# Gate and up tiles of a feed-forward block by Strassen's seven block products, on one Trainium2 core

### Which function is being tuned?

```python
D_FF = 2816

def swiglu(x, w_gu, w_down):
    gate, up = jnp.split(x @ w_gu, 2, axis=-1)
    return (jax.nn.silu(gate) * up) @ w_down

...
    h = h + 0.5 * rmsnorm_2(swiglu(rmsnorm_2(h, norm_g[0]), ffn1_gu, ffn1_down), norm_g[1])
...
    h = h + 0.5 * rmsnorm_2(swiglu(rmsnorm_2(h, norm_g[4]), ffn2_gu, ffn2_down), norm_g[5])
```

### What was edited?

For pairs 4 to 19 of each of the four gate-up stages, the block matrix of two output tiles by two halves of the features times two halves of the features by two halves of the tokens is computed as seven block products instead of eight (Strassen's scheme in Winograd's form). Each product takes four blocks of 128 features, 256 tokens and three matmuls. GpSimd forms four sums of weight blocks for each unit, ScalarE rounds them, VectorE takes their remainders; VectorE and ScalarE form four sums of x once a stage. Each product accumulates in its own half of a PSUM bank (a pair holds four banks), and VectorE adds the products to gate and up. In these pairs GpSimd makes the low part of two blocks of a unit, VectorE that of four. The input of down is kept whole, and is rounded from the third-last pair on. The loads and GpSimd's loops over rounds of three units are unrolled where a round has such units. PSUM banks are given out by tables instead of a ring, with waits for each bank's earlier owner. The blocks of the 16 pairs are laid out in another order in the stream.

```diff
@@ -54,6 +54,10 @@
 LB_FLOOR = 1e-30
 PLE_T = PLE // P
 
+SUM_PAIRS = tuple(range(4, 20))
+A11, A12, A22, A21 = (slice(n, n + 2) for n in (0, 2, 4, 6))
+S1, S2, S3, S4 = (slice(n, n + 2) for n in (0, 2, 4, 6))
+ACT_OVER_SUMS = 16
 
 D_FOUR = 512
...
@@ -265,8 +273,18 @@
         sq_sum = at("sq_sum", CONST + 13 * KB, [SEQ])
         tmp = [at(f"tmp{i}", DYN + 88 * KB + 2 * KB * i, [SEQ]) for i in range(3)]
         SM = DYN + 94 * KB
-        act_hi = at("act_hi", DYN, [FT, SEQ], F32R)
-        act_lo = at("act_lo", DYN + 44 * KB, [FT, SEQ], F32R)
+        act_raw = at("act_raw", DYN, [FT, SEQ])
+        act_lo = at("act_lo", DYN, [FT, SEQ], F32R)
+        act_hi = [at("act_hi", DYN + 44 * KB, [ACT_OVER_SUMS, SEQ], F32R),
+                  at("act_hi_late", 64 * KB, [FT - ACT_OVER_SUMS, SEQ], F32R)]
+        x_whole = at("x_whole", DYN + 28 * KB, [KT, SEQ])
+        x_sums = at("x_sums", DYN + 44 * KB, [4, KT // 2, HALF])
+        x_sums_lo = at("x_sums_lo", DYN + 44 * KB, [4, KT // 2, HALF], F32R)
+        x_sums_hi = at("x_sums_hi", DYN + 60 * KB, [4, KT // 2, HALF], F32R)
+        w_sums = at("w_sums", DYN + 76 * KB, [SLOTS, UNIT, P])
+        w_sums_lo = at("w_sums_lo", DYN + 76 * KB, [SLOTS, UNIT, P], F32R)
+        w_sums_hi = at("w_sums_hi", 36 * KB, [SLOTS, UNIT, P], F32R)
+        merged = at("merged", DYN + 90 * KB, [6, HALF])
 
...
@@ -455,8 +500,19 @@
                 while split[0] < upto:
                     u = split[0]
                     pool.wait_ge(unit_high, u + 1 - WHOLE_UNITS)
-                    low_part(u % SLOTS).then_inc(unit_split, 1)
+                    (sum_part(u) if u in sum_units else low_part(u % SLOTS)).then_inc(unit_split, 1)
                     split[0] += 1
+
+            def sum_part(u):
+
+                w, s, i = raw[:, u % SLOTS], w_sums[:, u % SLOTS], u % SLOTS
+                pool.tensor_tensor(s[:, S1], w[:, A22], w[:, A21], ALU.add).then_inc(*done("w_added", (u, 1)))
+                pool.tensor_tensor(s[:, S3], w[:, A11], w[:, A21], ALU.subtract)
+                pool.wait_ge(*after("w_added", (u, 1)))
+                pool.tensor_tensor(s[:, S2], s[:, S1], w[:, A11], ALU.subtract).then_inc(*done("w_added", (u, 2)))
+                pool.tensor_tensor(wlo[:, i, A22], w[:, A22], whi[:, i, A22].bitcast(F32), ALU.subtract)
+                pool.wait_ge(*after("w_added", (u, 2)))
+                return pool.tensor_tensor(s[:, S4], w[:, A12], s[:, S2], ALU.subtract)
 
             def own_terms(g):
...
@@ -547,9 +602,20 @@
                     if u >= WHOLE_UNITS + SLOTS:
 
                         act.wait_ge(*after("product", ("unit", u - SLOTS)))
-                    act.activation(whi[:, u % SLOTS], raw[:, u % SLOTS], ACT.Copy)\
+                    used = slice(0, 6 if u in sum_units else UNIT)
+                    act.activation(whi[:, u % SLOTS, used], raw[:, u % SLOTS, used], ACT.Copy)\
                         .then_inc(*done("unit_high", ("unit", u)))
                     cast[0] += 1
+
+            summed = [WHOLE_UNITS]
+
+            def sum_highs(upto):
+
+                for u in range(summed[0], upto):
+                    if u in sum_units:
+                        act.wait_ge(unit_split, u + 1 - WHOLE_UNITS)
+                        act.activation(w_sums_hi[:, u % SLOTS], w_sums[:, u % SLOTS], ACT.Copy).then_inc(*done("sum_high", u))
+                summed[0] = max(summed[0], upto)
 
             def tile_ready(stage, m, k):
 
@@ -599,6 +665,8 @@
                         act.activation(xhi[:, k], h[:, k], ACT.Copy, scale=gain[:, k:k + 1])\
                             .then_inc(*done("x_high", (q, k)))
                     squares("h_sq", q, k, h[:, k])
+                    if q[1] in (0, 2):
+                        act.activation(x_whole[:, k], h[:, k], ACT.Copy, scale=gain[:, k:k + 1]).then_inc(*done("x_whole", (q, k)))
 
             def log_and_exp():
 
@@ -1064,14 +1132,39 @@
                     high_parts(units_to(q) + SLOTS + 4)
                     if s in (0, 2):
                         gu = ("gu", layer, s // 2)
+                        for n in range(4):
+                            act.wait_ge(*after("x_summed", (q, n)))
+                            act.activation(x_sums_hi[:, n], x_sums[:, n], ACT.Copy).then_inc(*done("x_sum_high", (q, n)))
+
+                        def act_highs(ks):
+
+                            for k in ks:
+                                act.wait_ge(*after("act_formed", (q, k)))
+                                act.activation(hi_of(k), act_raw[:, k], ACT.Copy).then_inc(*done("act_high", (q, k)))
+
                         for j in range(FT):
+                            own = units_to(q) + 2 * j
+                            high_parts(own + SLOTS + 1)
+                            sum_highs(own + SLOTS)
+                            if j in SUM_PAIRS:
+                                act.wait_ge(*after("product", ("first_sum", q, j)))
+                                if j > SUM_PAIRS[0]:
+                                    act.wait_ge(*after("merged", (q, SUM_PAIRS[SUM_PAIRS.index(j) - 1], 2)))
+                                act.activation(merged[:, 0], bank[acc_of[first_tile[gu] + 2 * j]][:, 0:HALF], ACT.Copy)\
+                                    .then_inc(*done("first_copied", (q, j)))
+                            if j == FT - 1:
+                                act_highs(range(8, 12))
                             tile_ready(gu, 2 * j + 1, KT)
+                            high_parts(own + SLOTS + 2)
+                            sum_highs(own + SLOTS + 1)
                             act.wait_ge(*after("gate_scaled", (q, j)))
                             act.activation(tmp[0][:], tmp[0][:], ACT.Silu).then_inc(*done("silu", (q, j)))
-                            act.wait_ge(*after("act_formed", (q, j)))
-                            act.activation(act_hi[:, j], tmp[1][:], ACT.Copy).then_inc(*done("act_high", (q, j)))
-                            if j == 0:
-                                high_parts(units_to(q) + SLOTS + 5)
+                            if j == FT - 3:
+                                act_highs(range(4))
+                            elif j == FT - 2:
+                                act_highs(range(4, 8))
+                        high_parts(units_to(q) + 2 * FT + SLOTS)
+                        act_highs(range(12, FT))
                         y_out(("down", layer, s // 2), q, FT, y_over_x)
                     elif s == 1:
 
@@ -1854,25 +1947,101 @@
                         boundary(before, y, q, gains(before[0], 2 * before[1] + 1), gains(layer, 2 * s))
                     if s == 1:
                         hgrn_clear(layer)
+                    if s in (0, 2):
+                        x_parts = x_whole[:, :, :].rearrange("p (g i) (e t) -> p i e g t", i=2, e=2)
+                        for n, (x_i, x_e, less) in enumerate(((0, 1, x_parts[:, 0, 0]), (1, 1, x_parts[:, 0, 1]),
+                                                              (1, 1, x_sums[:, 0]), (1, 0, x_sums[:, 2]))):
+                            if n == 0:
+                                v.wait_ge(*after("x_whole", (q, KT - 1)))
+                            elif n >= 2:
+                                v.wait_ge(*after("x_summed", (q, (0, 2)[n - 2])))
+                            v.tensor_tensor(x_sums[:, n], x_parts[:, x_i, x_e], less, ALU.subtract)\
+                                .then_inc(*done("x_summed", (q, n)))
                     v.wait_ge(*after("inverse", ("pre", q)))
                     if s in (0, 2):
                         gu = ("gu", layer, s // 2)
+                        own = first_block[gu] // UNIT
+
+                        def whole_low(u):
+
+                            if u in sum_units:
+                                i = u % SLOTS
+                                v.wait_ge(*after("unit_high", ("unit", u)))
+                                v.tensor_tensor(wlo[:, i, 0:4], raw[:, i, 0:4], whi[:, i, 0:4].bitcast(F32), ALU.subtract)\
+                                    .then_inc(*done("whole_low", u))
+
+                        def sum_low(u):
+
+                            if u in sum_units:
+                                i = u % SLOTS
+                                v.wait_ge(*after("sum_high", u))
+                                v.tensor_tensor(w_sums_lo[:, i], w_sums[:, i], w_sums_hi[:, i].bitcast(F32), ALU.subtract)\
+                                    .then_inc(*done("sum_low", u))
+
+                        def x_sum_low(n):
+
+                            v.wait_ge(*after("x_sum_high", (q, n)))
+                            v.tensor_tensor(x_sums_lo[:, n], x_sums[:, n], x_sums_hi[:, n].bitcast(F32), ALU.subtract)\
+                                .then_inc(*done("x_sum_low", (q, n)))
+
+                        def act_lows(ks):
+
+                            for k in ks:
+                                v.wait_ge(*after("act_high", (q, k)))
```

(177 more changed lines are left out.)

29 lines of the change are left out of this document (15 added, 14 removed).

### What did one profiled run look like?

How to read it: one execution, slowest core, us unless ns; L and a number is a source line. 1 busy time by engine, 2 the same in 40 slices (tenths; PEclk the granted TensorE clock), 3 DMA queues, 4 the chain that set the end, 5 groups by cost and what they waited for, 6 DMA issues and landing times.

```text
span 2633.5 us, 33506 instructions
## 1 busy us (share of the span) xinstructions
PE 2578.4 (98%) x12364; PEld 2073.3 (79%) x12364; DVE 1121.7 (43%) x1733; ACT 989.1 (38%) x1470; POOL 1239.3 (47%) x1632
## 2 busy tenths in 40 slices
PE   7999999999999999999999999999999999999997
PEld 3888777778888877778888887888888778888886
DVE  7888666633221067734221046222028655222025
ACT  6234333443323244543233245233234454332234
POOL 1334377555555544135554545555544324555543
PEclk9999999999999999999999999999999999999999
DMA  7212111223332322023333332333322212333332
GB/s 304 67 59 92 48 45 42 95 88 97 98 99 90 103 87 72 27 72 96 96 97 95 98 96 89 99 99 97 96 88 79 64 33 88 97 98 100 94 97 76
DMA packets 63813, 234.22 MB, mean 89 GB/s; under 512 B 7360, under 2 KB 8000, under 8 KB 63168
## 3 DMA queue, kind: packets, MB, share of 16 engines
q1 hardware_dynamic: 61616, 223.06, 26.8%
q10 hardware_dynamic: 2064, 9.26, 1.0%
HBM read 230.00 MB, written 2.10 MB: 88 GB/s over the span
## 4 chain that ended last, share of the span: by engine, by line
PE 90%; DVE 5%; ACT 2%; issue 2%; POOL 1%; DMA 1%; SPq 0%; ACTq 0%; DVEq 0%; POOLq 0%
PE banks L1992 23%; PE banks L1982 23%; PE banks L1983 23%; PE banks L2373 2%; PE banks L2379 2%; PE banks L2374 2%; POOL wlo L450 1%; PE banks L2066 1%; PE banks L2156 1%; DVE banks L1168 1%; PE banks L2494 1%; PE banks L2443 1%; PE banks L2445 1%; DVE h L1172 1%; PE banks L2444 1%
## 5 line engine op out<-in xcount | busy, mean ns | idle before, releaser
L450 POOL TENSOR_TENSOR wlo<-raw,whi 128x256 fp32r<-128x256 f32 x1584 | 1160.8, 767 | 1324.5 <-ACT whi L550 1324.4
L1982 PE MATMUL banks<-xhi,whi 128*128 128x512 f32 x1920 | 752.3, 392 | 2.1 <-DVE z L1883 2.1
L1983 PE MATMUL banks<-xhi,wlo 128*128 128x512 f32 x1920 | 747.4, 389 | 0.0
L1992 PE MATMUL banks<-xlo,whi 128*128 128x512 f32 x1952 | 732.9, 391 | 2.2 <-DVE xlo L1176 2.2
L550 ACT ACTIVATE whi<-raw 128x1024 fp32r<-128x1024 f32 x396 | 415.4, 1054 | 352.4 <-PE banks L1992 339.0
L1992 PEld LDWEIGHTS banks<-xlo,whi 128*128 128x128 f32 x1952 | 365.5, 188 | 83.3 <-issue 3.8
L1982 PEld LDWEIGHTS banks<-xhi,whi 128*128 128x128 f32 x1920 | 360.4, 188 | 81.1 <-DVE z L1883 2.9
L1983 PEld LDWEIGHTS banks<-xhi,wlo 128*128 128x128 f32 x1920 | 360.4, 188 | 76.1 <-issue 1.9
L1982 PE MATMUL banks<-act_hi,whi 128*128 128x512 f32 x704 | 273.9, 389 | 0.0
L1983 PE MATMUL banks<-act_hi,wlo 128*128 128x512 f32 x704 | 273.9, 389 | 0.0
L1992 PE MATMUL banks<-act_lo,whi 128*128 128x512 f32 x704 | 273.9, 389 | 0.0
(11 more groups left out here) (448 smaller groups left out, 3195.7 us busy)
## 6 DMA issues: line engine op xcount, KB each, us to landing
raw<-in_stream SPq DMA_DIRECT2D x396, 512.0 KB, 3.5
ada_raw<-in_stream SPq DMA_DIRECT2D x24, 512.0 KB, 7.3
h<-in_x ACTq DMA_DIRECT2D x2, 2048.0 KB, 9.2
out<-h SPq DMA_DIRECT2D x4, 512.0 KB, 2.6
ctx_raw<-in_ctx ACTq DMA_DIRECT2D x1, 1024.0 KB, 13.7
dft_t<-in_dft_t ACTq DMA_DIRECT2D x1, 1024.0 KB, 4.8
ple_raw<-in_ple ACTq DMA_DIRECT2D x2, 512.0 KB, 3.5
mixpar<-in_mixpar ACTq DMA_DIRECT2D x2, 384.0 KB, 4.3
```

The costliest lines, as they stand in the source:

```text
L450: piece = pool.tensor_tensor(wlo[:, i, s], raw[:, i, s], whi[:, i, s].bitcast(F32), ALU.subtract)
L1982: pe.matmul(acc[acc_of[t]][:], whi[:, u % SLOTS, i], x_h, start=(k == 0), stop=False, skip_group_check=split)
L1983: pe.matmul(acc[acc_of[t]][:], wlo[:, u % SLOTS, i], x_h, start=False, stop=False, skip_group_check=split)
L1992: mm = pe.matmul(acc[acc_of[t]][:], whi[:, u % SLOTS, i], x_l, start=False, stop=(k == k_tiles - 1), skip_group_check=leading and m < leads)
```

### How fast was the old version?

| | |
|---|---|
| time, median of 3 runs | 2636.39 us (2636.32 to 2637.84) |
| span of the profiled execution | 2633.5 us |
| TensorE busy | 2578.4 us, 98% |
| VectorE, ScalarE, GpSimd busy | 1121.7 us (43%), 989.1 us (38%), 1239.3 us (47%) |
| chain that ended last | TensorE 90%, VectorE 5%, ScalarE 2% |
| granted TensorE clock | 1.00 in the stretches looked at |

### What did the forecast say?

A closed round of 10.6 us through GpSimd, ScalarE and VectorE, not TensorE, was to set most pairs: 17 us saved, some 10 more from first pairs, 4 charged for stage starts, net -23, so 2613 us, range 2583 to 2652.

### What happened to the run time?

New time over old: 1.0166, so slower.

The kernel got slower: 2679.8 us (2678.3 to 2681.74) against 2636.36 us, a ratio of 1.0166 with a 95% interval of 1.0152 to 1.018. The forecast was 2613 us, with a range up to 2652.

What follows compares the result with a forecast made beforehand.

Steps and rivals of the forecast that it cites:

- closed round: Seven-product gate-up pairs: a loop through GpSimd, ScalarE and VectorE takes 10.6 us, sets most pairs, saving 17 us in all.
- What TensorE saves: Gate-up pairs: 84 products of 256 columns at 119.3 ns cost 10.02 us, not 10.88; 55 us if nothing else waited.
- The term at fault: GpSimd's five operations on a pair's second unit: 826 ns each where VectorE was busy, so 4.13 us.
- six hand-overs: Passes between engines within one pair's round: estimated at 0.08 us each, taking 10.1 us to 10.6.
- VectorE's own work: VectorE in the seven-product gate-up pairs: about 8.7 us a pair, which just fits.
- The start of a stage: Four gate-up stage starts: sums of x and extra copies lie mostly under plain pairs; 4 us charged.
- The slack of the first pairs: First pairs of each gate-up stage: still about 2.5 us of slack, saving some 10 us more in all.
- Down's late rounding: Rounding of down's input: keeps ahead of TensorE; no cost given.
- The rival named in the forecast: Gate-up pairs: VectorE and GpSimd slow each other, round 11.3 us, costing 27 us, about 2663 us; slower given 0.26.

### Why was the prediction wrong?

The change computes 16 of 22 gate-up pairs by seven block products instead of eight and forms the sums on the other engines; it took 2679.8 us against 2636.4, where 2613 was forecast. **The main cause: VectorE and GpSimd are now busy most of the time, VectorE mostly on operations with both inputs in SBUF, and such an operation and one of GpSimd hold each other up.** GpSimd's five operations on a unit took 5.66 us instead of about 3.7 (five at the 0.74 us that one took beside VectorE operations that read PSUM). They are part of a closed round of dependent steps through GpSimd, ScalarE and VectorE, which took 11.46 us a pair, against 10.88 before. When most of VectorE's remainders were taken away and the count and shapes of TensorE's products kept, the mean of GpSimd's five operations fell from 1.09 to 0.82 us, a pair took 10.04 us, and the kernel 2608.4 us. The hold acts twice: in the two profiled executions, 46.4 us apart, the 16 pairs cost 19.5 us over the four stages and the starts of the stages 18.1.

- **What TensorE saves was close.** The forecast took 119.3 ns for a product of 256 columns, 10.02 us a pair and 55 us in all. With VectorE lightened TensorE ran at 119.5 ns without a gap, and 16 pairs took 161.3 us instead of 174.1, about 51 us over four stages. The seven products are cheaper; the rest of the machine did not keep up.

- **The closed round was found, but mis-sized: this is the step that failed.** The forecast saw that the cast of a pair's second unit stands behind silu on ScalarE and so closes a loop through all three engines, and gave it 10.6 us. It measured 11.46. The term at fault is GpSimd's: 826 ns an operation, 4.13 us for five, taken from an early stretch "where VectorE was busy". There VectorE's costliest operations, 111 of its 405 us, read PSUM. The rest of the round took 5.80 us where the forecast had 6.45; in that sum six hand-overs stand at 0.08 us each without a row, and the trace has 0.03 to 0.08 us at the four changes of engine. With GpSimd at 4.13 us the round would have come to 9.93 us (an estimate: 11.46 - 5.66 + 4.13), and TensorE, not the round, would have set the pair. The test that settles it added eight VectorE operations a pair to the kernel before: with one input in PSUM GpSimd kept 739 ns, with two in SBUF it went to 1143 ns and VectorE's own from 698 to 1054 ns. The remainders of weights and sums, the scaling and the gating of the new kernel are of the second kind: 42 of VectorE's 52 us between 720 and 780 us. The Trainium skill, page "SBUF — State Buffer", section "Who interferes with whom", states this: a VectorE instruction with two SBUF inputs contends with a GpSimd instruction that reads SBUF; one with at most one SBUF input, outside the modes that use two ports, does not. The trace agrees, by these numbers.

- **VectorE's own work, put at 8.7 us a pair, grew for the same reason.** It was busy 51.90 of 60 us, 9.9 us a pair. That still fits into 11.46 us, but no longer leaves room below TensorE's 10.04; its scaling of up took 1.22 us beside GpSimd where the scaling of gate took 0.73.

- **The start of a stage was charged 4 us and cost 18.** The four sums of x are VectorE operations with both inputs in SBUF as well. They did not lie under plain pairs: they stretched GpSimd's low parts for the first plain pair, TensorE paused 3.7 us in three of four stages, and behind one of the pauses the granted clock was 0.66 over 5 us, with steps of up to 0.43 us instead of 0.23 for eight products, about 1.6 us more. With the sums moved later that pause fell to 0.17 us and a new one of 3.93 us stood where they had gone. With only one seven-product pair in a stage the kernel still took 2655.1 us, so 19 to 20 of the 43 us do not depend on the 15 other pairs.

- **The slack of the first pairs was underrated.** The forecast gave the first pairs of a stage, which still run ahead of the round, 2.5 us; 16 rounds of 11.46 would take 183.4 us, and 178.7 were measured in three of the stages, so 4.6 us of slack softened the loss. In the second stage the first three pairs took 10.07, 10.08 and 10.37 us. Pairs 4 to 19 then cost 19.5 us in all.

- **Down's late rounding does not quite keep ahead, where the forecast said that it does.** Down and its boundary took 1.1 us more in each of four stages. In the second of them TensorE's step grows at three places, from 0.23 to between 0.40 and 0.48 us: two products start as a remainder of down's input on VectorE ends (1442.40, 1444.81), one as GpSimd's low parts end, four of which took 5.60 us beside such remainders (1452.93). No run changed this.

- **The rival named in the forecast came true in its mechanism.** It was VectorE and GpSimd slowing each other to a round of 11.3 us, which costs 27 us and gives 2663 us. The round was 11.46; the pairs cost less than its 27 us, 19.5, and the starts of the stages, 18.1 us, it left out. It had been held for the less likely way, though the two lists of work with both inputs in SBUF could have been added up beforehand.

- **Order was a small part.** With the cast moved ahead of silu the round is open, yet the kernel took 2665.5 us: GpSimd, its operations still lengthened, was then busy 60.00 of 60 us and set 11.15 us a pair.

### What carries over to other kernels?

Before moving work from TensorE to VectorE and GpSimd, sort VectorE's operations by where their inputs lie. Those with two inputs in SBUF lengthened GpSimd's operations here and were lengthened by them (739 to 1143 ns, 698 to 1054 ns); those with an input in PSUM ran beside it for nothing (739 ns with and without). A price read from a stretch in which an engine's neighbour was "busy" need not hold where that neighbour does another kind of operation: an operation of GpSimd took 0.83 us there and 1.09 us on average in the new kernel.

### What did the runs show of the hardware that I had not expected?

- Eight VectorE multiplications a pair, whose result nobody read, took a kernel that TensorE bounds from 2636 to 2776 us when both inputs lay in SBUF, and to 2669 us when one lay in PSUM.
- The hold lasts for most of what is left of the other's operation: GpSimd's operation that began 0.23 us after VectorE's remainder of 1.35 us took 1.72 us, 0.98 more than its 0.74 in the clear.
- The same page of the Trainium skill, same section, says: "Issue order, not op shape, decides who blocks." The trace agrees in that either engine can be the one held, and that it is the one that started later: GpSimd, 0.23 us behind VectorE's remainder, with 1.72 us; VectorE's scaling, 0.50 us behind a GpSimd operation, with 1.22 us.
